# One sample sequence's scores: another order, another bank, other waits

**Profiler page.** One profiled execution on the slowest core, in us unless ns is written; L12 is line 12 of the kernel. 1 busy time (PEld: TensorE's weight loads), 2 busy tenths in 40 slices (PEclk: granted clock), 3 DMA queues, 4 the chain that ended last, 5 costly groups with the idle time before them and its releaser, 6 DMA issues.

```text
span 1948.0 us, 25068 instructions
## 1 busy us (share of the span) xinstructions
PE 1809.2 (93%) x8916; PEld 1473.1 (76%) x8916; DVE 1260.2 (65%) x1728; ACT 957.2 (49%) x1218; POOL 74.5 (4%) x141
## 2 busy tenths in 40 slices
PE   6999999999886799999889699999999999999997
PEld 4798999999544667777665478888888888888885
DVE  5467355542356555455550688988898988889895
ACT  4433333321133444333330366767676767686763
POOL 0000000000001101222100000000000000000000
PEclk9999999999896999989987799999999999999998
DMA  7442333431503000111101168989898989898983
GB/s 283 130 140 86 131 130 132 150 130 44 225 34 123 24 4 28 31 37 37 30 0 49 71 256 332 364 327 357 327 361 320 373 307 383 303 375 328 352 329 130
DMA packets 71469, 368.91 MB, mean 189 GB/s; under 512 B 8240, under 2 KB 18752, under 8 KB 34336
## 3 DMA queue, kind: packets, MB, share of 16 engines
q1 hardware_dynamic: 64256, 351.82, 47.9%
q0 software_dynamic: 5408, 11.43, 2.0%
q10 hardware_dynamic: 1728, 4.63, 0.6%
HBM read 365.61 MB, written 2.24 MB: 189 GB/s over the span
## 4 chain that ended last, share of the span: by engine, by line
PE 85%; DVE 8%; issue 3%; ACT 3%; DMA 1%; DVEq 0%; SPq 0%; ACTq 0%; PEldq 0%
PE bank L1459 22%; PE bank L1461 21%; PE bank L1460 21%; PE bank L1499 2%; PE bank L1614 2%; PE bank L1754 2%; PE bank L1866 1%; PE bank L1848 1%; DVE at_r L900 1%; PE bank L1874 1%; PE bank L1738 1%; PE bank L1796 1%; ACT at_r L793 1%; PE bank L1645 1%; PE bank L1443 1%
## 5 line engine op out<-in xcount | busy, mean ns | idle before, releaser
L1459 PE MATMUL bank<-at_r,at_r 128*128 128x512 f32 (+2 forms) x1968 | 720.5, 366 | 23.6 <-PE bank L1461 9.0
L1461 PE MATMUL bank<-at_r,at_r 128*128 128x512 f32 (+2 forms) x1968 | 707.8, 360 | 0.0
L1460 PE MATMUL bank<-at_r,at_r 128*128 128x512 f32 (+2 forms) x1968 | 707.2, 359 | 0.0
L1237 DVE TENSOR_TENSOR at_r<-at,at_r 128x2048 fp32r<-128x2048 f32 x264 | 597.0, 2289 | 73.3 <-ACT at_r L793 69.1
L793 ACT ACTIVATE at_r<-at 128x2048 fp32r<-128x2048 f32 x264 | 496.0, 1913 | 1.7 <-PE bank L1461 1.7
L1459 PEld LDWEIGHTS bank<-at_r,at_r 128*128 128x128 f32 (+1 forms) x1968 | 368.8, 187 | 81.7 <-issue 17.6
L1461 PEld LDWEIGHTS bank<-at_r,at_r 128*128 128x128 f32 (+1 forms) x1968 | 368.6, 187 | 51.4
L1460 PEld LDWEIGHTS bank<-at_r,at_r 128*128 128x128 f32 (+1 forms) x1968 | 369.4, 188 | 46.9
L900 DVE TENSOR_TENSOR at_r<-at,at_r 128x2048 fp32r<-128x2048 f32 x57 | 130.3, 2289 | 104.5 <-ACT at_r L553 104.4
L553 ACT ACTIVATE at_r<-at 128x2048 fp32r<-128x2048 f32 x57 | 108.9, 1912 | 132.9 <-PE bank L1461 93.5
L1180 DVE TENSOR_REDUCE sks<-at 128x8 f32<-128x1024 f32 x64 | 78.1, 1220 | 108.2 <-ACT at L746 108.2
(11 more groups left out here) (304 smaller groups left out, 1598.0 us busy)
## 6 DMA issues: line engine op xcount, KB each, us to landing
at<-in_m_un SPq DMA_DIRECT2D x264, 1024.0 KB, 4.8
at<-in_d_gu SPq DMA_DIRECT2D x22, 1024.0 KB, 4.9
at<-in_w_in SPq DMA_DIRECT2D x16, 1024.0 KB, 6.1
at<-in_d_down SPq DMA_DIRECT2D x11, 1024.0 KB, 4.9
at<-in_w_out SPq DMA_DIRECT2D x8, 1024.0 KB, 5.0
at<-in_c_lat POOLq DMA_DIRECT2D x64, 128.0 KB, 2.3
at<-in_w_o SPq DMA_DIRECT2D x2, 2048.0 KB, 15.2
at<-in_w_uq SPq DMA_DIRECT2D x2, 1152.0 KB, 14.3
```

What stands on the lines that cost most here:

```text
L1237: TT(low_part[raw_slot[q]], raw[raw_slot[q]], high_part[hi_slot[q]].bitcast(f32), SUB).then_inc(u_lo, 1)
L1459: mm(out, xh, wh, start=first, stop=False)
L1460: mm(out, xh, wl, start=False, stop=False)
L1461: return mm(out, xl, wh, start=False, stop=last)
```

**Timings so far.**

| | us |
|---|---|
| median of 3 runs | 1943.01 |
| the runs | 1943.01, 1944.66, 1942.67 |
| profiled execution, time | 1949.89 |
| its span (first to last instruction) | 1948.0 |
| mean granted clock of TensorE | 0.949 |

**Computes.**

```
k   = einsum('tr,rhd->thd', c, w_uk)                  # 8 heads of 128 for each position
r   = rsqrt(mean(k * k, -1) + EPS)                    # key factor by position and head
s   = einsum('bqhr,bkr->bhqk', q_abs, c) * r + einsum('bqhd,bkd->bhqk', q_rope, kr)
s   = where(kpos <= qpos, s * ATTN_SCALE, -inf)
o   = einsum('bhqk,bkr->bqhr', softmax(s), c)
```

**Patch.** It touches the functions of a sequence and nothing else of the kernel.

- VectorE makes the copy of the key factor (L1189) right after `rstd`; the split of the next pages 0 and 1 comes behind it.
- The new tokens' small scores (L1794 and L1797) go to the last 128 columns of bank 5, which page transposes don't use; the factor transposes fill banks 3 and 2. The product with the new scores and its mask are done first, before the two large ones.
- TensorE transposes the key factors between pages 0 and 1 of the next sequence. The products of page 0 wait only for `sb_ev`, those of page 1 for `rr_ev`; `ss_a` is waited for before the transpose of page 1.
- The next sequence's page 2 is transposed, copied out and split in this sequence's part too, and its page 0 is squared and summed there, all before ScalarE's exponent or VectorE's wait for it.
- One wait on `rr_ev` is added behind the last sequence.

```diff
@@ -395,8 +395,7 @@
 
         def rr_bank(p, n=1):
 
-            b, c = (bank[3], p) if p < 4 else (bank[2], p - 3) if p < 7 else (bank[4], 3)
-            return b[0:64, c * P:(c + n) * P]
+            return bank[3 if p < 4 else 2][0:64, p % 4 * P:(p % 4 + n) * P]
 
         def is_last(b):
             return isinstance(b, int) and b == DEC_BATCH - 1
@@ -735,31 +734,36 @@
                 A(PT[:, 0:8, :], bank[6].rearrange("p (k q) -> p k q", k=8), ACT.Copy)
                 A(PT[0:64, 8, :], bank[7][0:64, 0:64], ACT.Copy).then_inc(st_done, 1)
 
+            def key_squares(b, p, first=False):
+                act.wait_ge(kk_mm, 8 * b + p + 1)
+                if not first:
+                    act.wait_ge(kk_red, 8 * b + p)
+                for hf in range(2):
+                    i = A(sjunk[:, 4 * hf:4 * hf + 4, :],
+                          bank[2 * (p % 2) + hf].rearrange("p (h d) -> p h d", h=4), ACT.Square)
+                i.then_inc(kk_sq, 1)
+
             def seq_act(b, par, kth, first):
                 for p in range(N_PAGES):
-                    if 0 < p < N_PAGES - 1:
+                    if 0 < p < N_PAGES - 1 and (first or p > 1):
                         evacuate_page(b, p + 1)
-                    act.wait_ge(kk_mm, 8 * b + p + 1)
-                    if not (first and p == 0):
-                        act.wait_ge(kk_red, 8 * b + p)
-                    for hf in range(2):
-                        i = A(sjunk[:, 4 * hf:4 * hf + 4, :],
-                              bank[2 * (p % 2) + hf].rearrange("p (h d) -> p h d", h=4), ACT.Square)
-                    i.then_inc(kk_sq, 1)
+                    if first or p:
+                        key_squares(b, p, first and p == 0)
                     if p == 2 and not first:
                         evacuate_probs(b - 1)
                 for n in range(3):
                     act.wait_ge(sb_mm, 3 * b + n + 1)
-                    src = bank[n][0:64, :] if n < 2 else bank[2][0:64, 64:128]
+                    src = bank[n][0:64, :] if n < 2 else bank[5][0:64, 448:512]
                     A(S[0:64, n * 512:n * 512 + src.shape[1]], src, ACT.Copy).then_inc(sb_ev, 1)
                 if not is_last(b):
                     evacuate_page(b + 1, 0)
+                for n in range(2):
+                    act.wait_ge(rr_tr, 2 * b + n + 1)
+                    A(Rs[0:64, n * 512:(n + 1) * 512], rr_bank(4 * n, 4), ACT.Copy).then_inc(rr_ev, 1)
+                if not is_last(b):
                     evacuate_page(b + 1, 1)
-                for n, pages in ((0, [(0, 4)]), (1, [(4, 7), (7, 8)])):
-                    act.wait_ge(rr_tr, 2 * b + n + 1)
-                    for p0, p1 in pages:
-                        i = A(Rs[0:64, p0 * P:p1 * P], rr_bank(p0, p1 - p0), ACT.Copy)
-                    i.then_inc(rr_ev, 1)
+                    key_squares(b + 1, 0)
+                    evacuate_page(b + 1, 2)
                 act.wait_ge(ss_done, b + 1)
                 A(S[0:64, :], S[0:64, :], ACT.Exp, bias=st[0:64, SNM:SNM + 1], scale=ATTN_SCALE,
                   accum_out=st[0:64, SSUM:SSUM + 1]).then_inc(se_exp, 1)
@@ -1161,6 +1165,10 @@
                 CP(OLTs[:, bass.ds(b, 1), :, :, :].rearrange("p a r h q -> p (a r h q)"), bank[7][:, 128:256])\
                     .then_inc(so_done, 1)
 
+            def key_sums(b, p):
+                dve.wait_ge(kk_sq, 8 * b + p + 1)
+                RED(sks[:, p, :], sjunk, AX, ADD).then_inc(kk_red, 1)
+
             SEQ_LINKS = 16
             seq_base = count[0]
 
@@ -1172,38 +1180,43 @@
                     dve.wait_ge(sb_mm, 3 * b)
                 pick_query(b)
                 for p in range(N_PAGES):
-                    if 0 < p < N_PAGES - 1:
+                    if 0 < p < N_PAGES - 1 and (first or p > 1):
                         page_low(b, p + 1)
-                    dve.wait_ge(kk_sq, 8 * b + p + 1)
-                    if p == 0 and not first:
-                        dve.wait_ge(rr_tr, 2 * b)
-                    RED(sks[:, p, :], sjunk, AX, ADD).then_inc(kk_red, 1)
+                    if first or p:
+                        key_sums(b, p)
                     if p == 3 and not first:
                         take_out(b - 1)
                 dve.wait_ge(kk_red, 8 * b + 8)
                 k = sks[:, :, :].rearrange("p a h -> p (a h)")
                 rstd(k, k, 1.0 / D_NOPE)
+                if not first:
+                    dve.wait_ge(rr_tr, 2 * b)
+                CP(sksb[:, :, :].rearrange("p a (h q) -> p (a h) q", h=8), k.unsqueeze(2).to_broadcast([P, 64, 8]))\
+                    .then_inc(kk_rstd, 1)
+                new = slice(PAST_LEN, NKEYS)
+                dve.wait_ge(sb_ev, 3 * b + 3)
+                TT(stmp[0:64, new], bank[5][0:64, 384:448], Rs[0:64, new], MUL).then_inc(ss_a, 1)
+                dve.wait_ge(ss_a, 3 * b + 1)
+                link(TT(stmp[0:64, new], stmp[0:64, new],
+                        K[0:64, C_NEWM:C_NEWM + 512].rearrange("p (b k) -> p b k", b=8)[:, bass.ds(b, 1), :]
+                        .rearrange("p a k -> p (a k)"), ADD))
                 if not is_last(b):
                     page_low(b + 1, 0)
-                    page_low(b + 1, 1)
-                CP(sksb[:, :, :].rearrange("p a (h q) -> p (a h) q", h=8), k.unsqueeze(2).to_broadcast([P, 64, 8]))\
-                    .then_inc(kk_rstd, 1)
                 for n in range(2):
                     dve.wait_ge(sa_mm, 2 * b + n + 1)
                     dve.wait_ge(rr_ev, 2 * b + n + 1)
                     c = slice(n * 512, (n + 1) * 512)
                     TT(stmp[0:64, c], bank[6 + n][0:64, :], Rs[0:64, c], MUL).then_inc(ss_a, 1)
-                new = slice(PAST_LEN, NKEYS)
-                dve.wait_ge(sb_mm, 3 * b + 3)
-                TT(stmp[0:64, new], bank[2][0:64, 0:64], Rs[0:64, new], MUL).then_inc(ss_a, 1)
+                if not is_last(b):
+                    page_low(b + 1, 1)
                 dve.wait_ge(ss_a, 3 * b + 3)
-                link(TT(stmp[0:64, new], stmp[0:64, new],
-                        K[0:64, C_NEWM:C_NEWM + 512].rearrange("p (b k) -> p b k", b=8)[:, bass.ds(b, 1), :]
-                        .rearrange("p a k -> p (a k)"), ADD))
-                dve.wait_ge(sb_ev, 3 * b + 3)
                 link(TT(S[0:64, :], stmp[0:64, :], S[0:64, :], ADD))
+                if not is_last(b):
+                    page_low(b + 1, 2)
                 link(RED(st[0:64, SMX:SMX + 1], S[0:64, :], AX, ALU.max))
                 TS(st[0:64, SNM:SNM + 1], st[0:64, SMX:SMX + 1], -ATTN_SCALE, None, MUL).then_inc(ss_done, 1)
+                if not is_last(b):
+                    key_sums(b + 1, 0)
                 dve.wait_ge(se_exp, b + 1)
                 link(V_.reciprocal(st[0:64, SRC:SRC + 1], st[0:64, SSUM:SSUM + 1]))
                 TS(S[0:64, :], S[0:64, :], st[0:64, SRC:SRC + 1], None, MUL).then_inc(se_prob, 1)
@@ -1768,9 +1781,9 @@
                     pe.wait_ge(pg_lo, 8 * b + p + 1)
                     if not (first and p < 2):
                         pe.wait_ge(kk_sq, 8 * b + p - 1)
-                    if not first and p < 2:
+                    if not first and p == 0:
                         pe.wait_ge(sb_ev, 3 * b)
-                        pe.wait_ge(ss_a, 3 * b)
+                    if not first and p == 1:
                         pe.wait_ge(rr_ev, 2 * b)
                     for hf in range(2):
                         for r in range(2):
@@ -1789,31 +1802,32 @@
                         i = products(bank[6 + n][0:64, :], [x[:, r, :] for x in qabp],
                                      [x[:, r, n * 512:(n + 1) * 512] for x in cTp], r == 0, r == 1)
                     i.then_inc(sa_mm, 1)
-                pe.wait_ge(kk_sq, 8 * b + 8)
+                pe.wait_ge(kk_sq, 8 * b + 7)
                 for r in range(2):
-                    mm(bank[2][0:64, 0:64], qab[:, r, :], cTn[:, r, SEQ:NTOK], start=(r == 0), stop=(r == 1))
+                    mm(bank[5][0:64, 384:448], qab[:, r, :], cTn[:, r, SEQ:NTOK], start=(r == 0), stop=(r == 1))
                 for n in range(2):
                     mm(bank[n][0:64, :], qrb[0:64, :], krT[0:64, n * 512:(n + 1) * 512], start=True, stop=True).then_inc(sb_mm, 1)
-                mm(bank[2][0:64, 64:128], qrb[0:64, :], krTn[0:64, SEQ:NTOK], start=True, stop=True).then_inc(sb_mm, 1)
+                mm(bank[5][0:64, 448:512], qrb[0:64, :], krTn[0:64, SEQ:NTOK], start=True, stop=True).then_inc(sb_mm, 1)
                 if not is_last(b):
                     pe.wait_ge(pg_first[1 - par], 64 * (kth + par) + 64)
                     page_tr(b + 1, 1 - par, 0)
-                    pe.wait_ge(sb_ev, 3 * b + 3)
-                    page_tr(b + 1, 1 - par, 1)
-                else:
-                    pe.wait_ge(sb_ev, 3 * b + 3)
                 pe.wait_ge(s_const, 32)
                 pe.wait_ge(kk_rstd, b + 1)
                 for n in range(2):
                     for p in range(4 * n, 4 * n + 4):
```

(5 more changed lines are left out.)

**Outcome.** Change in run time: -1.8%.

The changed kernel took 1908.1 us (median of 4 runs, 1907.4 to 1910.9) beside 1943.7 for the kernel before, a ratio of 0.982 with a 95% interval of 0.9803 to 0.9837. Two later comparisons, beside more runs of the kernel before, gave 1903.4 and 1902.9 us, ratios 0.9793 [0.978, 0.9807] and 0.9793 [0.9781, 0.9806]. So the gain is 36 to 41 us, about 2% of the time; 39.9 and 1903 were forecast.

A forecast was written before the change was run, and what follows sets the result against it. TensorE's idle time plus slow clock at sequence changes was taken as the bound. 21.04 - 15.4 = 5.64 us a boundary, seven times 39.5, plus 0.4, gave 39.9 off 1943.0: 1903.1 us, range 1895 to 1926.

The forecast's parts named there:

- The sum: Whole kernel: 5.64 us saved at each of seven sequence boundaries, 39.5, plus 0.4 at the last sequence: 39.9 us.
- Copy first: Key-factor copy at a boundary: starts at +2.59 instead of +4.59, factor transposes at +3.15, TensorE idle 0.25 instead of 1.71.
- Waits by bank: Products of page 0 at a boundary: no longer held by rr_ev or ss_a, they start at +4.5.
- Pages ahead: Before the exponent: VectorE stands 1.7 us for page 2; scaled probabilities come at +13.1, in time by 0.2 to 0.3.
- rival 2: VectorE's chain is later and the probabilities miss page 2: an extra 1.0 gives 1910 us; inside the range, no separate chance.
- What is late next: Page 3's products at a boundary: wait for VectorE's split, start at +15.4 instead of +14.6, new idle time 0.8 us.
- My list of signs: Expected profile signs: the two TensorE waits shrink from 23.8 to about 2 us, seven stretches sum to 108 us.
- The clock: TensorE at the boundaries: new gaps of 0.25 and 0.8 us with dense products between, so full level was taken.
- Rivals 1 and 3: Clock falls again: at boundaries, 1920 or 1924 us (chance 0.22); before page 3 and over the outputs, 1960 us (0.04).
- rival 4: Page loads become the bound; they must land 4.8 us later to cost anything, 10 us to be slower; chance 0.01.
- the split of the old boundary: Mean stretch of 21.04 us at a sequence change in the kernel before: 2.9 slow clock, 18.1 order.
- rival 1's second price: Losing as much clock as today at the boundaries: 7 x (18.1 - 15.4) + 0.4 = 19 saved, 1924 us; rival's chance 0.22.

The follow-up runs named there:

- filled kernel: Kernel before, order and waits kept, with thirteen unread matmuls of 512 columns in TensorE's two idle times at each boundary: 1935.8 us, ratio 0.9962.
- filled kernel with the early pages: Kernel before with the thirteen added matmuls, the next page 2 taken and page 0 squared and summed ahead of the exponent: 1933.9 us, ratio 0.9952.
- copy_behind: Changed kernel with the split of the next page 0, but not page 1's, ahead of the key factor's copy again: 1920.8 us, ratio 0.9894.
- no_page_ahead: Changed kernel with page 2 not taken ahead and page 0's squares and sums behind the exponent again: 1931.0 us, ratio 0.9947.
- old_waits: Changed kernel with the three old waits before the products of pages 0 and 1, new banks kept: 1915.9 us, ratio 0.9871.
- copy_alone: Kernel before with only the key factor's copy put first and page 7's transposed factor moved to bank 0: 1925.2 us, ratio 0.9916.

**Why the prediction was right.**

*The sum.* 39.9 us forecast. Over the stage the profile gives 38.7 for the seven boundaries (forecast 39.5) and 0.4 for the tail (forecast 0.4: from the small scores to the transposes of the probabilities in the last sequence 11.39 before, 11.01 after). The timed difference was 35.6 at first, 39.6 and 41.2 later.

*A misread row.* The stretches of the earlier trace rows are said to end at page 3's first product, taken as 903.41. The trace has it earlier:

```profile
903.23 0.48 PE L1459 MATMUL bank<-at_r 128*128 128x512 f32 x1
```

The same 0.2 is in all seven: up to that product they sum to 145.9, mean 20.85, not 21.04. With that the forecast would have been 20.85 - 15.4 = 5.45 a boundary and 38.5 in all, nearer to the profile.

*Copy first.* The factor transposes at +3.15 forecast, +3.26 measured (+3.08 to +3.26 over the seven), with 0.37 idle instead of 0.25. Putting page 0's split ahead of it costs 1.1 at full clock, 1.2 was expected, and more with the clock.

*Waits by bank.* Page 0 at +4.5 forecast, +4.4 measured. Undoing the waits costs 1.70 a boundary; 1.35 was forecast.

*Pages ahead.* VectorE's stand for page 2 was forecast as 1.7, measured 1.63; the probabilities at +13.1, measured +13.15, with TensorE there at +13.55; no wait, so rival 2 did not come.

*What is late next.* Page 3's products at +15.4 forecast, +15.24 to +15.39 measured, behind VectorE's split of page 3, and a loss of 0.8, which the run with page 3 early gave back as 0.82. The named place and the named releaser were right. My list of signs gave 108 us for the seven stretches of the earlier trace rows; up to page 3's first product they sum to 107.1.

*The clock.* It stayed at full level at every boundary of three profiles, as taken. Rivals 1 and 3 did not come; at none of the boundaries did TensorE wait for a load of pages (rival 4). The reason given, that the new gaps are short, is borne out in part: with longer ones (1.5 to 2.6 us) the clock fell at some boundaries and held at others.

*The step that failed* is the split of the old boundary: "2.9 us of it are slow clock and 18.1 are the order" (the filled kernel's expectation has it as 2.8). I worked out the chain at full clock with TensorE's operations alone and did not ask who would be late next in the kernel before, though I did so for the changed one. With the clock held up and the order kept, a boundary fell by 1.2, not 2.9, and a wait on page 2 appeared. Page 3's first product came at +19.65 on average: of the 2.9, 1.2 are clock, 1.4 are that wait (page 2's products at +15.69, where the filled kernel with the early pages has +14.32), 0.2 the misread row, and 0.1 small things. The total was not hurt, because it came from the end of the new chain (+15.4) less the measured old one (21.04), and not from the split. But rival 1's second price ("losing as much clock as today" would still save 19) rested on that split and is not borne out: in `copy_behind` and `no_page_ahead`, where the clock fell again, it cost 1.6 each time.

The orders don't add up either. Undone one at a time from the changed kernel, as far as these edits undo them, the parts cost 1.7, 2.1 and 3.3 a boundary with the clock that they lose, 7.1 together, more than the 5.5 of the whole; made alone on the kernel before, the copy gains 2.8 and the pages nothing that shows. Each part uncovers the next wait. The bank and wait part alone on the kernel before was not tried, nor was the change of banks apart from the waits.

Not settled: why the first comparison gave 1908 us and the two later ones 1903. The seven boundaries sum to the same in their profiles within 0.1 us; the difference lies outside them, mostly ahead, or between executions.

**What to carry to other kernels.**

Where an idle time is followed by a slow clock, don't book the whole excess as clock: run the chain once at full clock on paper for every engine, and see which wait it uncovers. Cost an order by the place where the new chain ends, three or four operations past the edit, and name what is late there; here that place held the next 6 us. And an edit that shows no gain alone may be the largest part behind two others, so judge such parts by taking them out of the whole.

**What the runs showed of the hardware.**

The clock answered to gaps less regularly than I had assumed. One of 0.54 to 0.63 us at page 3 never cost it (21 boundaries of the changed kernel), and one of 1.48 to 1.53 between page 1's transposes and page 0's products never did (7 boundaries of `old_waits`). But a gap of 1.51 before the factor transposes kept it at three boundaries of `copy_behind` and lost it at three others. One of 1.94 to 1.97 before page 0's products lost it at 3 of 7 (`copy_alone`), one of 2.5 to 2.6 at page 2 at 6 of 7 (`no_page_ahead`), and the pair of 1.51 and 1.8 to 2.0 in the old order at 14 of 14. So the length of a gap alone doesn't tell; what else decides was not isolated.

What a lowered clock cost in time depended on what stood behind it. It was 1.6 to 1.7 us a boundary in `copy_behind` (40.3 against 38.6) and `no_page_ahead` (41.0 against 39.4). With the pages early in the old order it was 2.1 (43.36 without the fill, 41.29 with it, each in one profile, the first not a typical one). Where another wait came up at full clock it was less: 1.2 in the old order, and 0.24 in `copy_alone`.

The idle time that the timeline prints for TensorE is smaller than what the wait costs: 0.55 printed, 0.82 gained when it went, since the operation behind it then started 0.24 us inside the modelled length of the one before.
